# The pass-on of the sample's caches issued in the fourth group's mixer, with the order of work drawn up anew

### What is the reference?

```python
q, k, v, u = in_proj(rms_norm(x, g_mix_pre), w_in)
a = band_attn(q, k, v, att_rel_bias)                 # 8 heads, band of 9 chunks of 64
c = conv_branch(u_ext, w_dw, b_dw, conv_ln_g, conv_ln_b)
x = x + rms_norm(merge_out(a, c, g_attn_out, g_conv_out, w_out), g_mix_post)
x = x + rms_norm(mem_attn(rms_norm(x, g_mem_pre), mk, mv, w_mem_q, w_mem_o), g_mem_post)
x = x + rms_norm(sq_relu_mlp(rms_norm(x, g_ffn_pre), w_ffn_up, w_ffn_down), g_ffn_post)
# the sample's rolling buffers
s_k.append(k_all[:, T:]); s_v.append(v_all[:, T:]); s_c.append(u_ext[:, T:])
```

### What does the change do?

```diff
-    steps += attention_and_conv(0) + mixer_tail([0, SAMPLE]) + memory_attention([0, SAMPLE]) + [("pass",)]
+    steps += attention_and_conv(0) + mixer_tail([0, SAMPLE]) + memory_attention([0, SAMPLE])
     for g in range(1, 4):
...
+        if g == 3:
+            steps += [("pass",)]
         steps += [("xl", g, ti) for ti in range(4)] + attention_and_conv(g) + mixer_tail([g]) + memory_attention([g])
...
 TURNS = {
-    "PE": [(4, 8), (0, 23), (4, 3), (0, 2), (4, 2), (0, 2), (4, 3), (0, 1), (4, 2), (3, 8), (4, 3), (0, 3), (4, 2),
+    "PE": [(4, 8), (0, 23), (4, 3), (0, 4), (4, 4), (0, 1), (4, 1), (0, 3), (4, 2), (0, 2), (4, 3), (3, 8), (0, 1),
...
-           (3, 2), (1, 2), (3, 7), (4, 2), (3, 2), (4, 2), (3, 2), (4, 2), (3, 7), (2, 12), (3, 13), (0, 7), (3, 1),
+           (0, 4), (3, 1), (0, 1), (4, 2), (3, 1), (0, 1), (3, 1), (0, 1), (3, 1), (0, 5), (3, 1), (0, 6), (3, 1),
+           (0, 1), (3, 2), (0, 2), (3, 1), (2, 12), (3, 4), (0, 3), (1, 10), (3, 1), (1, 1), (3, 1), (0, 1), (3, 5),
...
-    "SP": [(0, 52), (5, 24), (0, 11), (3, 16), (0, 83), (3, 7), (0, 193), (2, 3), (0, 34), (2, 11), (0, 57), (2, 2),
-           (0, 50), (2, 3), (0, 18), (2, 6), (0, 5), (2, 2), (0, 3), (2, 2), (0, 114), (2, 22)],
+    "SP": [(0, 52), (5, 24), (0, 11), (3, 16), (0, 83), (3, 7), (0, 192), (2, 3), (0, 34), (2, 11), (0, 57), (2, 2),
+           (0, 50), (2, 3), (0, 18), (2, 3), (0, 5), (2, 3), (0, 3), (2, 2), (0, 2), (2, 2), (0, 113), (2, 22)],
 }
```

More of the change, by code:

```diff
@@ L372 @@
 TURNS = {
[35 rows of a table removed]
-    "ACT": [(4, 9), (0, 21), (4, 1), (0, 1), (4, 2), (0, 1), (4, 5), (0, 1), (3, 4), (4, 7), (0, 12), (5, 3), (0, 1),
[29 rows of a table removed]
-    "DVE": [(0, 7), (4, 11), (0, 18), (4, 2), (0, 2), (4, 4), (0, 1), (4, 1), (3, 6), (4, 1), (3, 1), (4, 1), (3, 1),
[30 rows of a table removed]
[35 rows of a table added]
+    "ACT": [(4, 9), (0, 23), (4, 8), (0, 7), (4, 2), (0, 2), (4, 1), (0, 1), (4, 2), (3, 4), (4, 2), (0, 1), (5, 4),
[28 rows of a table added]
+    "DVE": [(0, 7), (4, 9), (0, 18), (4, 3), (0, 1), (4, 2), (0, 1), (4, 1), (0, 1), (4, 2), (0, 2), (4, 2), (0, 2),
[28 rows of a table added]
 }
```

### Where does the old version spend its time?

How to read it: one execution, slowest core, us unless ns; L and a number is a source line. 1 busy time by engine, 2 the same in 40 slices (tenths; PEclk the granted TensorE clock), 3 DMA queues, 4 the chain that set the end, 5 groups by cost and what they waited for, 6 DMA issues and landing times.

```text
span 1120.0 us, 20970 instructions; the slowest of 8 cores (1113.9 to 1120.0 us)
## 1 busy us (share of the span) xinstructions
PE 1015.2 (91%) x6876; PEld 521.4 (47%) x6876; DVE 584.2 (52%) x926; ACT 678.2 (61%) x1515; POOL 88.2 (8%) x150
## 2 busy tenths in 40 slices
PE   3899867997899799999899989999998999999996
PEld 1355634543455345444446544444464544444442
DVE  4453888724626663543624787167457753372004
ACT  4666677743678845653466886556568772665334
POOL 1101100110001010001000000000000000000000
PEclk9999969998899999999999999999999999999998
DMA  9999988799799839969993333537982334268431
GB/s 200 208 234 118 140 178 191 161 185 227 153 198 206 254 74 242 248 199 215 319 297 122 114 114 117 203 110 243 283 279 88 113 120 168 109 199 289 153 111 75
DMA packets 58536, 203.16 MB, mean 181 GB/s; under 512 B 10370, under 2 KB 13232, under 8 KB 45216
## 3 DMA queue, kind: packets, MB, share of 16 engines
q0 software_dynamic: 38208, 145.94, 52.1%
q1 hardware_dynamic: 20224, 55.90, 16.6%
HBM read 190.10 MB, written 49.48 MB: 214 GB/s over the span
## 4 chain that ended last, share of the span: by engine, by line
PE 69%; ACT 9%; DVE 7%; issue 7%; DMA 6%; SPq 2%; ACTq 0%; DVEq 0%; POOL 0%; POOLq 0%
PE p_PB L899 20%; PE p_PB L1155 15%; PE p_PA L905 10%; PE p_PA L899 10%; PE p_PA L1055 2%; DMA s_ring<-wts 2%; PE p_PA L1018 2%; PE p_PA L1155 2%; PE p_PT L954 2%; SPq L1928 2%; DMA kout<-s_tC 1%; ACT s_P L1323 1%; PE p_PA L1035 1%; PE p_PB L905 1%; DMA s_U<-s_ustage 1%
## 5 line engine op out<-in xcount | busy, mean ns | idle before, releaser
L899 PE MATMUL p_PB<-s_hnB,s_ring 128*128 128x512 bf16 x1024 | 238.4, 387 | 4.8 <-DVE s_acc L1834 3.4
L1155 PE MATMUL p_PB<-s_ring,s_hid 128*128 128x512 bf16 x896 | 209.2, 383 | 2.6 <-ACT s_hid L1463 1.7
L899 PEld LDWEIGHTS p_PB<-s_hnB,s_ring 128*128 128x128 bf16 x1024 | 100.4, 99 | 121.5 <-issue 14.3
L1461 ACT ACTIVATE s_tCB<-p_PB 128x512 f32<-128x512 f32 (+1 forms) x160 | 82.2, 514 | 87.9 <-PE p_PB L899 84.2
L1155 PEld LDWEIGHTS p_PB<-s_ring,s_hid 128*128 128x128 bf16 x896 | 86.6, 99 | 100.9 <-issue 8.0
L899 PE MATMUL p_PA<-s_UV,s_ring 128*128 128x512 bf16 x544 | 124.2, 386 | 4.7 <-DMA s_ring<-wts 1.8
L905 PE MATMUL p_PA<-s_ring,s_mixT 128*128 128x512 bf16 x512 | 115.1, 380 | 2.3 <-DVE s_xt L1813 1.3
L1834 DVE TENSOR_TENSOR s_acc<-s_acc,p_PB 128x512 f32<-128x512 f32 x84 | 56.9, 683 | 114.8 <-PE p_PB L1155 114.8
L1463 ACT ACTIVATE s_hid<-s_tCB 128x512 bf16<-128x512 f32 x128 | 80.6, 630 | 12.3 <-ACT s_tCB L1461 0.8
L2021 POOL DMA_DIRECT2D s_ring<-copies x76 | 40.2, 529 | 585.9 <-PE p_PB L899 207.9
L899 PEld LDWEIGHTS p_PA<-s_UV,s_ring 128*128 128x128 bf16 x544 | 53.3, 99 | 68.9 <-issue 9.8
(11 more groups left out here) (245 smaller groups left out, 1402.1 us busy)
## 6 DMA issues: line engine op xcount, KB each, us to landing
s_ring<-copies POOLq DMA_DIRECT2D x76, 1024.0 KB, 7.4
s_ring<-wts POOLq DMA_DIRECT2D x34, 1024.0 KB, 22.4
copies<-s_ring POOLq DMA_DIRECT2D x27, 1024.0 KB, 20.4
s_xt<-xh SPq DMA_DIRECT2D x16, 512.0 KB, 12.2
y<-s_acc SPq DMA_DIRECT2D x14, 512.0 KB, 6.1
s_xs<-xh SPq DMA_DIRECT2D x12, 512.0 KB, 7.6
s_gbc<-gpost SPq DMA_DIRECT2D x12, 512.0 KB, 11.7
y<-s_xt SPq DMA_DIRECT2D x12, 512.0 KB, 3.9
```

The costliest lines, as they stand in the source:

```text
L899: m = mm(out[:, 0:n], lhsT=w[:, kc, oc * 128:(oc + 1) * 128], rhs=src[:, kc, c0:c0 + n], start=(kc == 0), stop=(kc == 7))
L1155: m = mm(out[0:r, :], lhsT=hidden(g)[:, (8 * c + kc) % 12, ti * 128:ti * 128 + r], rhs=w[:, kc, :], start=(kc == 0 and (c == 0 or not whol ...
L1461: activation(out=tCB[:, 0:n], in_=PB.of["up", g, c, j][:, 0:n], func=AF.Relu).then_inc(*up("relu", g, c, j))
```

### How long did it take before?

| | |
|---|---|
| time, median of 3 runs | 1125.59 us (1124.09 to 1170.27) |
| time of the profiled execution | 1121.13 us |
| span of its slowest core (7) | 1120.0 us |
| spans of the cores | 1113.9 to 1120.0 us |
| mean granted TensorE clock, core 7 | 0.968 of full speed |
| TensorE matmuls busy | 1015.2 us, 91% of the span |
| ScalarE, VectorE busy | 678.2 us (61%), 584.2 us (52%) |
| share of TensorE in the chain that ended last | 69% |
| share of DMA in that chain | 6% |

### What was expected?

TensorE was taken to bound the kernel, its matmuls filling 91% of the span. The terms, -2 us from the turns and 0 from the move, gave about 1123.5 us, with 1113 to 1134 as the range.

### What happened to the run time?

Faster: a run takes 1.2% less time than it did.

The changed kernel takes 1111.15 us (median of four runs, 1106.73 to 1234.44), and its ratio to the kernel before is 0.9881, 95% interval 0.9857 to 0.9905: some 13 us less of 1125.6. The longest times on both sides come from executions in which one die ran at a lower clock; the ratio leaves them out. The forecast was 1123.5 us with a range from 1113, so the gain is some 13 us where 2 us was forecast.

A forecast was written before the change was run, and what follows sets the result against it.

The forecast's parts named there:

- The pass-on costs nothing at either place: Two large transfers: removing them from 285 to 400 us gains about 0, at most 2 us; group 4's mixer costs 0 to 1.
- The order brings 2 to 4 us, less 1 us opened elsewhere: Reordered turns close a tenth to a fifth of some 19 us of TensorE gaps, opening about 1 us: net -2 us.
- four windows: TensorE gaps: 2.5 us from 300 to 330, 7.4 from 360 to 390, 5.1 from 500 to 560, 4.0 from 820 to 900.
- The changed order of groups 2 and 3 as the danger: Second and third group: convolution or norm queued behind MLP work opens 7.4 us twice, about 1139 us; slower by over 2%: 0.02.

### Why was the prediction wrong?

The main cause of the outcome is the new order of the steps, and through it shorter waits of TensorE and less time at half clock beside them. With the new order and the three transfers at their old place the kernel took 1109.0 us, ratio 0.9845 (0.9805 to 0.9885); with the transfers moved and the old order, 1125.0 us, ratio 0.999 (0.997 to 1.001).

**The pass-on costs nothing at either place.** The forecast had 0 to 2 us gained at the old place and 0 to 1 us lost at the new one. Moved alone it changed nothing that could be measured, and the largest waits of TensorE in the stretch behind it, 4.4 us on VectorE and 3.8 us on ScalarE, stayed to the tenth. The price held, its reason only in part. The forecast had the transfers fall into a stretch with a DMA share of 0.45, the average of 80 us; in the 20 us in which they are under way the share was 0.98 in the changed kernel, and 1.00 with the transfers moved alone. They cost nothing at a busy place either.

**The order brings 2 to 4 us, less 1 us opened elsewhere.** This is the term that failed. Gaps of TensorE closed by another order were the right mechanism for the larger part of the gain, but the size was wrong by a factor of seven, 14.5 us for a net 2: by so much the stretch from 294 to 894 us is shorter in the traces, as a mean of all cores. Two mistakes are in it.

- The gaps were counted in four windows, 19 us in 200 us of time. Between 294 and 894 us TensorE idles 34.3 us (mean of the six cores with complete records). And the share that an order can close was guessed as a tenth to a fifth, with no row behind it; the idle time fell to 23.8 us, by three tenths. Waits and small costs together fell from 62.0 to 52.7 us, in group 1 by 2.6, in group 2 by 0.2, in group 3 by 6.6.
- The price of a gap was taken as its idle time alone. Two of the forecast's four windows had a granted clock of 0.91 and 0.94, and it did not use that. Matmuls that run at half clock take twice as long: in a wait of 4.4 us in group 1 of the kernel before the clock fell to 1.2 GHz, and eight matmuls of 512 columns behind it took about 3.2 us where 1.7 is usual. By the estimate from the clock records, half clock added 11.4 us to the matmuls of this stretch before and 6.2 us after; in group 2 all 7.3 us at half clock disappeared. This is 5.2 of the 14.5 us, and it stands in TensorE's busy time, not in its idle time: on the six cores with complete records the busy time of the same matmuls fell from 565.8 to 560.6 us.

The Trainium skill, "TensorE: Matmul & The Clock Gate", section "What's actually happening", says that the gate passes half or all of the clock's pulses, by how busy TensorE has lately been. The traces agree: the clock records of the profiled executions, before, after and of the six other kernels, show full and half clock and no level between.

**The changed order of groups 2 and 3 as the danger.** The forecast saw its way to a slower kernel, about 1139 us and so outside its own range, in convolutions and norms queued behind MLP work. The opposite took place: with the new order behind group 1 alone the kernel ran at ratio 0.9858 (0.9809 to 0.9906). Before, the MLP of group 0 was finished and that of group 1 begun between group 2's keys and its values (519 to 587 us); in that block TensorE waited up to 3.7 us for the accumulation of group 0 and its clock fell at about 553 us on most cores. After, values and attention follow at once, and the same MLP steps lie between the scores.

**Why group 3 gained although its own order is worth nothing.** With the new order behind group 2 alone the kernel took 1127.4 us, ratio 1.001 (0.9991 to 1.0030): in group 3 the attention waited 4 us less, the projections 4 us more, and half clock added 2.6 us. The changed kernel also leaves most of the last down-projections of group 1's MLP for the time between group 3's projections, and lets group 2's up-projections wait for the attention. With seven of these down-projections put back where they were, it took 1116.2 us, ratio 0.9949 (0.9934 to 0.9964) in place of 0.9881; waits and rest between the projections rose from 2.9 to 9.4 us.

The Trainium skill, "Perfetto Trace Analysis", section "Optimization Strategy", says that where the most contended engine changes over time, interleaving the stages can improve performance. This case shows something narrower: TensorE is the busiest engine in every stretch, and what helped was to lay MLP matmuls between the steps of group 3's projections that wait on VectorE and on the convolution's shifted rows. The runs show a limit too: such work is a stock, and 12 us of it laid in one place are missing in another.

What is left open: how much of group 1's and group 2's gain each moved step brings, and whether VectorE's and ScalarE's order or TensorE's own counts for more. Group 2's new order between two stretches of the old one was not tried. That the half-clock phases follow from the waits is not shown: in the traces the two go together in time, but no run changed the one without the other, and in the changed kernel the clock still fell at the same two places of group 1 where no wait was longer than 1.0 us, for a shorter time.

### What carries over to other kernels?

Where one engine is busy for over 90% and steps can be merged in many orders, count its idle time over the whole stretch whose order changes, and add what half clock costs: here the kernel before had 62.0 us of waits and small costs and 11.4 us of clock in the 600 us whose order changed. Compare two orders at steps where both have done the same work, not at equal times. Treat independent matmuls as a stock to be shared out: a new order of one stage can be worth nothing (ratio 1.001) without the work that the stage before leaves it.

### What did the runs show of the hardware that was not expected?

Two transfers of 992 KB from DRAM to DRAM, issued where the DMA share was about 0.9 (0.95 in the 20 us from their issue), held up nothing that TensorE waited for: moved away from there, they left the time at ratio 0.999. The time from issue to landing was 16.1 and 20.0 us there and 16.2 and 19.3 us at the new place, where the share was 0.98.

A kernel that does the same matmuls had TensorE busy 5.2 us less between the same steps (565.8 to 560.6 us, means of six cores). Busy time at full and at half clock looks alike in the share of the span; only the granted clock beside it tells them apart.
